# Layer 1's S5 powers made in the dense feed-forward block and kept in DRAM, with splits of weights moved

### What does this kernel compute?

```
for l in (0, 1):
    hn = rmsnorm(x); proj = hn @ w_in[l]                       # 5632 columns
    A: layernorm(gelu(va)), gated by a 128x128 causal mix per head
    B: depthwise conv -> RG-LRU recurrence
    C (S5): a_bar = exp(lam * dt); b_bar = (a_bar - 1) / lam * b
       xs[t] = a_bar * xs[t-1] + b_bar @ u[t]; y = Re(c @ xs) + d * u
    x += (sum of three gated branches @ w_branch) @ w_out
    x += dense SwiGLU (l = 0)  or  top-2-of-8 SwiGLU experts (l = 1)
y = rmsnorm(x)
```

### What was edited?

VectorE makes layer 1's b_bar, `bpow` and `cpow` inside layer 0's feed-forward block, one of 24 passes behind every second group, in buffers that lie over weight buffers which are idle then. GpSimd's queue stores them to DRAM and, when the block's x is complete, loads them back into the buffers that layer 1's mixer reads; the second half of `bpow` is loaded when the first has been turned. Layer 1's first weight loads wait for the last pass and for the store of b_bar. In both mixers splits of weights stand at other places between the VectorE work, and `ST_K` goes from 3 to 4. A layer-1 call of `input_powers` or `output_powers` only makes its splits. The diff, cut to its core:

```diff
-ST_TRANS, ST_K, ST_U, ST_INJECT, ST_T, ST_Y, ST_Z, ST_GLU = 1, 3, 5, 7, 9, 12, 17, 20
+ST_TRANS, ST_K, ST_U, ST_INJECT, ST_T, ST_Y, ST_Z, ST_GLU = 1, 4, 5, 7, 9, 12, 17, 20
...
+        next_at = w_at + 4 * 3 * T
+        next_bcomp = [sb(f"next_bcomp{c}", [P, NST, HG], where=next_at + 1024 * c) for c in range(2)]
+        next_pow = [sb(f"next_pow{i}", [P, 2, NST // 2, (LC + 1) * HG], where=next_at + 2048 + 9216 * i) for i in range(2)]
+        assert next_at + 2048 + 2 * 9216 <= th_at
+        next_bbar = sb("next_bbar", [P, 2, NST, 2 * HG], where=raw_at)
+        next_cross = sb("next_cross", [P, NST // 2, (LC + 1) * HG], where=raw_at + 4096)
+        next_t = [sb(f"next_t{i}", [P, NST, HG], where=raw_at + 4096 + 1024 * i) for i in range(4)]
...
+        bbar_dram = nc.dram_tensor("bbar_scratch", [P, 2, NST, 2 * HG], F32).ap()
+        bpow_dram = nc.dram_tensor("bpow_scratch", [2, P, 2, NST // 2, LC * HG], F32).ap()
+        cpow_dram = nc.dram_tensor("cpow_scratch", [2, P, 2, NST // 2, (LC + 1) * HG], F32).ap()
...
             for l in range(DEPTH):
+                if l:
+                    sync.wait_ge(next_done, 1)
+                    sync.wait_ge(bbar_stored, 16)
...
+                    pool.memset(next_bbar[:, :, :, :], 0.0).then_inc(bbar_clear, 1)
...
                 if l:
+                    pool.wait_ge(next_ready, 1)
+                    pool.dma_start(bbar_dram, next_bbar[:, :, :, :]).then_inc(bbar_stored, 16)
+                    for h in range(2):
+                        pool.wait_ge(next_ready, 2 + h)
+                        pool.dma_start(bpow_dram[h], next_pow[h][:, :, :, 0:LC * HG]).then_inc(bpow_stored[h], 16)
+                    for h in range(2):
+                        pool.wait_ge(next_ready, 4 + h)
+                        pool.dma_start(cpow_dram[h], next_pow[h][:, :, :, :]).then_inc(cpow_stored, 16)
                     pool.wait_ge(x_ready, 16 * l)
-                    pool.memset(bbar[:, :, :, :], 0.0).then_inc(bbar_clear, 1)
+                    pool.wait_ge(bbar_stored, 16)
+                    for h in range(2):
+                        pool.wait_ge(bpow_stored[h], 16)
+                    pool.wait_ge(cpow_stored, 32)
+                    pool.dma_start(bpow[:, :, :, :], bpow_dram[0]).then_inc(bpow_loaded, 16)
                     load_ln(l)
+                    for h in range(2):
+                        pool.dma_start(cpow[:, :, NST // 2 * h:NST // 2 * h + NST // 2], cpow_dram[h]).then_inc(cpow_loaded, 16)
+                    pool.dma_start(bbar[:, :, :, :], bbar_dram).then_inc(bbar_loaded, 16)
...
+                if l:
+                    pool.wait_ge(turned_full, 8 * l + 4)
+                    pool.dma_start(bpow[:, :, :, :], bpow_dram[1]).then_inc(bpow_loaded, 16)
...
+                    if r == 2 and k == 5:
+                        for h in range(2):
+                            act.wait_ge(bpow_stored[h], 16)
+                        act.wait_ge(cpow_stored, 32)
...
-
-                split(0, 3)
+                split(0, 4)
...
                 chain(dve.tensor_tensor(phase, f.unsqueeze(2).to_broadcast(full), steps[:, :].unsqueeze(1).to_broadcast(full), ALU.mult))
+                split(0, 3)
                 chain(dve.tensor_scalar(turns_n, phase, 12582912.0, None, ALU.add))
...
+                def inputs(out, t, to):
+
+                    br, bi = (mat(k, 256).rearrange("p (s h) -> p s h", h=HG) for k in ("b_re", "b_im"))
+                    lay = l + 1 if to is next_bbar else l
+                    cr, ci = (bc(cst(r, lay), [P, NST, HG]) for r in (R_CR, R_CI))
+                    chain(dve.tensor_tensor(t[0], br, cr, ALU.mult))
+                    chain(dve.tensor_tensor(t[1], bi, ci, ALU.mult))
+                    chain(dve.tensor_tensor(t[2], br, ci, ALU.mult))
+                    chain(dve.tensor_tensor(t[3], bi, cr, ALU.mult))
+                    for c, op in ((0, ALU.subtract), (1, ALU.add)):
+                        chain(dve.tensor_tensor(out[c][:, :, :], t[2 * c], t[2 * c + 1], op))
+                    dve.wait_ge(bbar_clear, lay + 1)
+                    for c in range(2):
+                        for g in range(2):
+                            rng = slice(64 * g, 64 * g + 64)
+                            dve.tensor_copy(to[rng, c, :, HG * g:HG * g + HG], out[c][rng]).then_inc(bbar_ready, 1)
+                    dve.wait_ge(bbar_ready, 4 * (lay + 1))
+
+                def power_step(i, out, of, n0, j, t):
+
+                    full = [P, NST // 2, j, HG]
+                    pr, pi = (up[:, c, n0:n0 + NST // 2, 0:j].unsqueeze(3).to_broadcast(full) for c in range(2))
+                    re, im, re_i, im_i = (v.unsqueeze(2).to_broadcast(full) for v in of)
+                    o_r, o_i = (v[:, :, 0:j * HG].rearrange("p s (j h) -> p s j h", h=HG) for v in out)
+                    t = t[:, :, 0:j * HG].rearrange("p s (j h) -> p s j h", h=HG)
+                    if i == 0:
+                        chain(dve.tensor_tensor(o_r, re, pr, ALU.mult))
+                    if i == 1:
+                        chain(dve.tensor_tensor(t, im, pi, ALU.mult))
+                    if i == 2:
+                        chain(dve.tensor_tensor(o_r, o_r, t, ALU.subtract))
+                    if i == 3:
+                        chain(dve.tensor_tensor(o_i, re_i, pi, ALU.mult))
+                    if i == 4:
+                        chain(dve.tensor_tensor(t, im_i, pr, ALU.mult))
+                    if i == 5:
+                        chain(dve.tensor_tensor(o_i, o_i, t, ALU.add))
...
+                if l == 0:
+                    dve.wait_ge(layer_loaded, 32)
+                    inputs(bcomp, [accf[:, 256 * i:256 * i + 256].rearrange("p (s h) -> p s h", h=HG) for i in range(4)], bbar)
...
+                def powered(out, of, n0, j, ahead):
+
+                    for i in range(6):
+                        power_step(i, out, of, n0, j, cross)
+                        if i in ahead:
+                            split(l, ahead[i])
+
+                def input_powers(h, ahead):
+                    if l:
+                        split(l, max(ahead.values()))
+                        return
...
-                input_powers(0, (6, 7))
+                input_powers(0, {1: 6, 3: 7})
...
-                output_powers(0, (9, 10))
-                split(l, 12)
+                output_powers(0, {0: 9, 2: 10, 5: 11})
...
+                        if b == 0:
+                            split(l, 12)
...
-                input_powers(1, (13, 14))
+                split(l, 13)
+                input_powers(1, {0: 14, 3: 15})
...
                         chain(dve.tensor_tensor_scan(zf, d, zf, 0.0, ALU.mult, ALU.add))
+                    split(l, ahead[0])
                     o0, o1 = (sx[:, c, s0:s0 + half_, 1:NP + 1] for c in range(2))
...
                     chain(dve.tensor_tensor(o0, o0, t, ALU.subtract))
+                    split(l, ahead[1])
                     chain(dve.tensor_tensor(o1, z1, er, ALU.mult))
...
-                            split(l, 15)
+                            split(l, 16)
...
-                        output_powers(1, (16, 16))
+                        output_powers(1, {1: 16, 4: 17})
...
-                        states(s - ST_INJECT)
+                        states(s - ST_INJECT, ((22, 22), (23, 24))[s - ST_INJECT])
...
+                def next_constants(k):
+
+                    if k == -1:
+                        dve.wait_ge(layer_loaded, 64)
+                        inputs(next_bcomp, [t[:, :, :] for t in next_t], next_bbar)
+                        dve.sem_inc(next_ready, 1)
+                    if 0 <= k < 12:
+                        h = k // 6
+                        half_ = slice(NST // 2 * h, NST // 2 * h + NST // 2)
+                        b_ = [next_bcomp[c][:, half_] for c in range(2)]
+                        power_step(k % 6, [next_pow[h][:, c] for c in range(2)], b_ + b_, (l + 1) * NST + half_.start, LC, next_cross)
+                        if k % 6 == 5:
+                            dve.sem_inc(next_ready, 1)
+                    if 12 <= k < 24:
+                        h = k // 6 - 2
+                        half_ = slice(NST // 2 * h, NST // 2 * h + NST // 2)
+                        if k == 12:
+                            dve.wait_ge(c_ready, 4)
+                        if k % 6 == 0:
+                            dve.wait_ge(bpow_stored[h], 16)
+                        power_step(k % 6, [next_pow[h][:, c] for c in range(2)], [c[:, half_, i] for i in range(2) for c in cs],
+                                   (l + 1) * NST + half_.start, LC + 1, next_cross)
+                        if k % 6 == 5:
+                            dve.sem_inc(next_ready, 1)
+                        if k == 23:
+                            dve.sem_inc(next_done, 1)
...
                         if g or u:
                             usplit(g + 2)
+                        if g % 2:
```

(39 more changed lines are left out.)

### What did one profiled run look like?

The page is one execution under the profiler, slowest core; times in us unless marked ns, Lnnn a source line. Parts: engine busy times, 40 slices in busy tenths (PEclk is TensorE's granted clock), DMA queues, the critical chain, the costliest instruction groups (busy, mean ns, idle before and its releaser), DMA issues.

```text
span 1386.1 us, 22505 instructions
## 1 busy us (share of the span) xinstructions
PE 1278.4 (92%) x8926; PEld 1241.1 (90%) x8926; DVE 966.4 (70%) x1208; ACT 684.9 (49%) x788; POOL 87.7 (6%) x153
## 2 busy tenths in 40 slices
PE   4888699999999999788879999999999999999995
PEld 3877699899999999787778989989999999999995
DVE  7898833466556555488893345657888888888886
ACT  4555223345443343345622333457667676766663
POOL 5202102000200000000120200000000000000000
PEclk9999899999999999989999999979999999999997
DMA  6334745345554346032365444537887887987981
GB/s 225 111 100 100 138 137 150 105 154 178 203 175 145 126 150 212 32 124 92 96 105 166 124 122 149 203 137 284 329 325 286 328 330 280 338 339 276 333 328 47
DMA packets 47467, 262.77 MB, mean 190 GB/s; under 512 B 6049, under 2 KB 6625, under 8 KB 34833
## 3 DMA queue, kind: packets, MB, share of 16 engines
q1 hardware_dynamic: 42048, 243.55, 50.0%
q0 software_dynamic: 4752, 15.37, 5.7%
q10 hardware_dynamic: 576, 2.62, 0.5%
HBM read 255.89 MB, written 5.62 MB: 189 GB/s over the span
## 4 chain that ended last, share of the span: by engine, by line
PE 69%; DVE 20%; issue 7%; ACT 3%; DMA 0%; DVEq 0%; ACTq 0%; POOLq 0%
PE bank L1926 21%; PE bank L1928 20%; PE bank L1927 20%; DVE w_lo L1187 2%; DVE mw_lo L1193 2%; ACT mw_hi L837 1%; PE bank L2179 1%; PE bank L1917 1%; DVE x L1820 1%; PE bank L2048 1%; PE s_bank L2048 1%; DVE cross L1372 1%; ACT w_hi L830 1%; PE bank L2008 1%; DMA small<-small_in 0%
## 5 line engine op out<-in xcount | busy, mean ns | idle before, releaser
L1193 DVE TENSOR_TENSOR mw_lo<-mraw,mw_hi 128x2816 fp32r<-128x2816 f32 x96 | 295.9, 3089 | 41.2 <-ACT mw_hi L837 41.0
L1926 PE MATMUL bank<-hn_hi,w_hi 128*128 128x320 f32 x656 | 218.4, 333 | 46.9 <-DVE w_lo L1187 34.3
L837 ACT ACTIVATE mw_hi<-mraw 128x2816 fp32r<-128x2816 f32 x96 | 245.3, 2555 | 17.7 <-PE bank L1928 17.7
L1927 PE MATMUL bank<-hn_lo,w_hi 128*128 128x320 f32 x656 | 209.6, 320 | 0.0
L1928 PE MATMUL bank<-hn_hi,w_lo 128*128 128x320 f32 x656 | 209.4, 319 | 0.0
L1187 DVE TENSOR_TENSOR w_lo<-raw,w_hi 128x1024 fp32r<-128x1024 f32 x128 | 154.9, 1226 | 55.0 <-ACT w_hi L830 51.8
L1926 PEld LDWEIGHTS bank<-hn_hi,w_hi 128*128 128x128 f32 x656 | 129.5, 197 | 55.0 <-DVE w_lo L1187 38.5
L1926 PE MATMUL bank<-mw_hi,x_hi 128*128 128x352 f32 x512 | 168.5, 329 | 4.6 <-DVE x_lo L1761 3.0
L1928 PE MATMUL bank<-mw_hi,x_lo 128*128 128x352 f32 x512 | 165.7, 324 | 0.0
L830 ACT ACTIVATE w_hi<-raw 128x1024 fp32r<-128x1024 f32 x128 | 132.7, 1051 | 66.7 <-PE bank L1928 47.2
L1927 PE MATMUL bank<-mw_lo,x_hi 128*128 128x352 f32 x512 | 165.1, 322 | 0.0
(11 more groups left out here) (443 smaller groups left out, 2790.1 us busy)
## 6 DMA issues: line engine op xcount, KB each, us to landing
mraw<-w_moe_in SPq DMA_DIRECT2D x96, 1408.0 KB, 7.6
raw<-w_in_in SPq DMA_DIRECT2D x88, 512.0 KB, 3.8
uraw<-w_gu_in SPq DMA_DIRECT2D x44, 512.0 KB, 3.8
raw<-w_br_in SPq DMA_DIRECT2D x24, 512.0 KB, 3.8
uraw<-w_dn_in SPq DMA_DIRECT2D x16, 704.0 KB, 4.1
raw<-w_wo_in SPq DMA_DIRECT2D x16, 512.0 KB, 3.7
toep<-k_scratch POOLq DMA_DIRECT2D x16, 256.0 KB, 10.0
pl<-pl_in POOLq DMA_DIRECT2D x2, 1840.0 KB, 8.3
```

The source lines that it names most:

```text
L837: act.activation(mw_hi[c % MSPLIT][:, :], mraw[slot][:, :], ACT.Copy).then_inc(hi_ready, 1)
L1193: dve.tensor_tensor(mw_lo[c % MSPLIT][:, :], mraw[c % MRAW][:, :], mw_hi[c % MSPLIT][:, :].bitcast(F32), ALU.subtract).then_inc(lo_ready, 1)
L1926: pe.matmul(out, w_h[k], x_h[k], start=start and k == 0, stop=False)
L1927: pe.matmul(out, w_h[k], x_l[k], start=False, stop=False)
```

### How long did it take before?

| | |
|---|---|
| time, median of 3 runs | 1388.09 us (1387.96 to 1388.24) |
| profiled execution, its own time | 1387.86 us |
| its span | 1386.1 us |
| TensorE busy | 1278.4 us (92%) |
| VectorE busy | 966.4 us (70%) |
| ScalarE busy | 684.9 us (49%) |
| GpSimd busy | 87.7 us (6%) |
| TensorE waits for `w_lo`, 540 to 740 us | 15.0 us |
| span's chain of waits that ended last: TensorE, VectorE | 69%, 20% |

### What was expected?

The prediction took VectorE to set the pace in the mixers. From 1388 us it took 20 for layer 1 and 3 for layer 0, and added 2 for the feed-forward block and reloads: 1367 us, range 1354 to 1380.

### Did it help?

Faster: a run takes 1.5% less time than it did.

The kernel after takes 1367.36 us (median of 4 runs, 1364.93 to 1368.32) against 1388.16 us before: ratio 0.9845, 95% interval 0.9828 to 0.9862, or 20.8 us less by the medians. The profiled execution took 1366.96 us, its span is 1364.8 us.

A forecast was written before the change was run, and what follows sets the result against it.

The forecast's parts named there:

- 20 us won in layer 1: Layer 1's mixer: 18 power steps, about 24 us of VectorE work behind v's normalisation, leave the chain; 20 us taken.
- 3 in layer 0: Layer 0's mixer: better split places and later K product give 3 of 22 us low-part and 5 us power waits.
- 2 lost in the feed-forward block: Feed-forward block and start of layer 1: 2 us charged for the moved steps and reloading about 4 MB.
- Only passes behind the arrival of v count: Layer 1's mixer: twelve output and six input steps, about 24 us, lie behind v's normalisation, where the chain is VectorE alone.
- The cap: Layer 1's mixer, 640 to 760 us: TensorE's idle 20.8 us plus lowered clock 10.4 us, 31 us at most.
- The feared case: Feed-forward block: each of 24 steps delays a PSUM drain TensorE awaits; 31 us lost, about 1404 us; slower given 0.05.

### Why was the prediction right in its sum and off in its terms?

**The main cause.** Making layer 1's S5 powers in the feed-forward block takes VectorE passes out of the stretch of layer 1's mixer in which the chain of waits ran through VectorE (from 629 to 681 us of the kernel before, all of the chain but about 7 us). With that move alone, splits and K product as before, the kernel took 1373.93 us against 1388.90 (ratio 0.9889, interval 0.9874 to 0.9904), and layer 1's mixer was 15.7 us shorter, all of it between the statistics of v and the recurrence, which took 50.9 us in place of 66.6. The other part, splits at better places and a later K product, took 1378.65 us alone and shortened layer 0's mixer by 4 us in that profile (on average by 5 in four profiles with that code).

**Total and direction: right.** The prediction named 1367 us; the kernel took 1367.36. The terms were 20 us won in layer 1, 3 in layer 0 and 2 lost in the feed-forward block; the profiles show 16.3, 6.6 (about 5 on average) and 0.7. One gain was set too high, the other gain too low and the cost too high, and they cancelled: that the sum hit to within 0.4 us is luck, its direction and rough size are not.

**Only passes behind the arrival of v count: right, and tested.** The prediction left out B and the first six input passes, some 11 us of VectorE's work ahead of the normalisation of v (six of its 18 passes stand not behind the normalisation but inside it, between the statistics of v and its scaling). Nine extra passes of 1.24 us whose results nothing reads, 11 us, put there left the time at 1367.44 us; the same nine behind the statistics of v gave 1373.41 us. A count of busy time alone can't tell the two apart; the idle time that ends with ScalarE's delivery of v, 5.9 us long before, can.

**The 20 us in layer 1: the term that was mis-sized.** The prediction took 18 passes, about 24 us, as lying on the path, capped them at 31 us, TensorE's idle time and lowered clock from 640 to 760 us, and took 20; the profile gave 16.3. The cap was drawn over the wrong stretch. The passes stood between the statistics of v and the recurrence, where TensorE was idle only 12.3 of 66.6 us, at a granted clock of 0.92. By the prediction's own sum the most to win there was about 12.3 + 66.6 x 0.08 = 17.6 us (an estimate). After, this stretch takes 52.4 us, TensorE is busy 50.4 us of it and the granted clock is 1.00, so hardly anything is left to win. About half of the 20.8 us of idle time in the cap, 10.2 us, lies in the 40 us behind the start of the recurrence and stayed: TensorE is busy 29.8 of them before and 29.9 after, at a granted clock of 0.87 both times. The recurrence and the state blocks are still VectorE's there, 12.5 us from the recurrence's first pass to the first state block before and after.

VectorE's order of time shows where passes gave less than their length. With the powers moved alone, so that every step kept its number of splits, six input passes between the scaling of v and the convolution gave 7.7 us, all of their 7.4. Six output passes between the statistics and the scaling gave 3.6 of 8.2, since VectorE then waited 4.6 us for ScalarE. Six output passes between the convolution and the spatial mix gave 5.4 of 8.2, since its waits for TensorE's results grew from 5.1 to 8.2 us. In the kernel after, where splits stand at other places, the same steps won 3.6, 5.4 and 8.3 us, and 3.2 us were lost between the mix and the recurrence, where the K product's drain had moved to and VectorE waits for high parts. In that kernel the wait ahead of the scaling is 3.90 us for ScalarE's root of the variance, which stands in ScalarE's order behind high parts and the drains of two convolution tiles (for which ScalarE waited 2.0 and 1.1 us for TensorE) and is led in by a table load. Six extra passes put back at that place cost only 1.5 of their 7.4 us, which shows the same from the other side.

The table load ahead of the root took 1283 ns in this trace, and the root begins 1.30 us behind the load's start. The Trainium skill (ScalarE: Activation LUTs, section "What ACT_TABLE_LOAD costs") gives about 1283 ns for the load of any set; the trace agrees. It adds a drain of about 1380 ns to every switch of sets; no such time shows here.

**The 3 us in layer 0: too low.** Layer 0 went from 349.8 to 343.2 us, and to 345 to 346 us in three further kernels with the same code there. The prediction saw that no VectorE work goes away and gave little for its order. But TensorE's waits for low parts in layer 0 fell from 20.5 us (the prediction had put them at 22) to 11.4 us, and the wait of 5.0 us for the output powers vanished, against 6.0 us that came up ahead of the second half of the input powers. With the K product at its old slot layer 0 took 347.9 us, with only the K product moved 349.6; each alone gives less than both. How the 5 us divide between the two is not settled, since profiles with the same code in layer 0 differ by 2.7 us.

**The parts do not add up.** Alone they give 10.3 and 15.0 us, together 20.8. In layer 1 both remove the same idle time of TensorE: the other splits and the later K product are worth 7.7 us there with the powers still in the mixer, and 0.6 us without them (323.7 against 323.1 us). With the powers moved alone TensorE is idle only 0.8 of the 50.9 us between the statistics of v and the recurrence, so that nothing is left for the splits to win there. The prediction did not count them twice, as it gave the splits to layer 0 alone.

**The feed-forward block takes the passes for almost nothing: right.** The feared case, each moved pass holding back a drain that TensorE waits for, did not come. VectorE's busy time in the block rose from 130.2 to 160.3 us and the block from 238.0 to 238.7 us; TensorE was busy 228.2 and 227.9 us. Over the five profiles with the passes in the block and the three without them the mean is 239.1 and 238.7 us, less apart than profiles of one kind. TensorE's waits in the block rose only from 9.8 to 10.8 us. VectorE was waiting anyway: its waits for TensorE's results fell from 43.2 to 17.4 us, those for high parts from 50.8 to 44.6. A moved pass takes 1.22 us for 128x1024 and 1.35 us for 128x1152, as in the mixer. The Trainium skill (VectorE: DVE Perf Modes, section "The TRN2 errata") gives (N+151)/0.96 ns for an f32 `tensor_tensor` add, checked there at 512 and 2048 columns. As an estimate it makes 1.22 and 1.36 us of these passes, multiplications as well as sums; the trace agrees to within 0.01 us.

### What carries over to other kernels?

Work that depends on weights alone can be made in a stage where its engine waits, and parked in DRAM; its worth is not its busy time but that part of it which stands behind the last input of its stage. Before summing such passes, look at each gap that they fill for the next wait in line (here ScalarE's root and high parts, and TensorE's results), and cap the sum by the idle time of the busiest engine in that stretch and in no other. What a moved pass was worth is read from a kernel in which nothing else moved. Extra passes without a reader, put at two places in equal number, tell cheaply which of an engine's time is on the path.

### What did the runs show of the hardware that was not expected?

The 5 MB stored and the 5 MB loaded again raised the traffic from 262.77 to 272.74 MB without a stall that shows in the weights: the loads of the mixers' input weights landed in 4.2 us (median) instead of 3.8, the four of the GLU weights in 6.0 instead of 5.2, and the others within 0.1 us of before. The reloads took 5.0 and 7.4 us for a half of the input powers, 12.5 (median) for a half of the output powers and 14.1 for b_bar, and TensorE did not wait for them. Stage lengths of the same code differ from kernel to kernel: layer 0's mixer by 2.7 us in four profiles, the feed-forward block by 1.6 us in the five with the passes and by 2.2 in the three without. Of the 2.7 us, 1.3 are idle time of TensorE (41.1 and 42.4 us) and 1.4 its busy time for the same work (302.1 and 303.5 us). So single profiles don't settle differences of that size.
